# First piece from rows that are not normalised, second piece by chunks, modulation rows spread out

## The edit

The first piece is made from x times scale alone, neither normalised nor shifted. VectorE multiplies its results by the root of each token (RCOL) and adds the shift's product with the weights (SHOUT0), a row that TensorE makes with 16 small products, before ScalarE puts them away. The squares are added up on VectorE and summed in one product for each half of the tokens. x arrives in four parts between the modulation pieces. The second piece is also taken by chunks, into PG and PM, with its own normalised and shifted rows, which overwrite the first ones. Modulation pieces 2 and 4 go from TensorE to VectorE, piece 6 the other way, and pieces 8 to 23 are spread over later stages.

```diff
-ADA_PE = (0, 1, 2, 3, 4, 5, 7)
-STREAM = [("ada", 0), ("w", 0)] + [("ada", e) for e in range(1, 8)] + [("w", 1)] + [("ada", e) for e in range(8, 11)]
-STREAM += [("w", 2)] + [("ada", e) for e in range(11, 14)] + [("w", 3), ("ada", 14), ("ada", 15), ("w", 4), ("w", 5), ("ada", 16), ("w", 6)]
-STREAM += [("w", 7), ("ada", 17), ("ada", 18), ("w", 8), ("ada", 19), ("w", 9), ("ada", 20), ("w", 10), ("ada", 21), ("w", 11)]
-STREAM += [("ada", 22)] + [("w", n) for n in range(12, 17)] + [("ada", 23)] + [("w", n) for n in range(17, 20)]
+ADA_PE = (0, 1, 3, 5, 6, 7)
+STREAM = [("ada", 0), ("w", 0)] + [("ada", e) for e in range(1, 8)] + [("w", 1), ("w", 2), ("ada", 8), ("w", 3), ("ada", 9), ("w", 4)]
+STREAM += [("w", 5), ("ada", 10), ("w", 6), ("w", 7), ("ada", 11), ("ada", 12), ("w", 8), ("ada", 13), ("ada", 14), ("w", 9)]
+STREAM += [("ada", 15), ("ada", 16), ("w", 10), ("ada", 17), ("w", 11), ("ada", 18), ("w", 12), ("ada", 19), ("w", 13), ("w", 14)]
+STREAM += [("w", 15), ("ada", 20), ("w", 16), ("ada", 21), ("w", 17), ("ada", 22), ("ada", 23), ("w", 18), ("w", 19)]
+ROWS_BEFORE = {("ada", 0): 0, ("ada", 2): 1, ("ada", 4): 2, ("ada", 5): 3}
 STREAM += [("w", n) for n in range(20, NP)]
 
 
-ADA_OUT = {8: 1.1, 9: 1.2, 10: 1.3, 11: 1.4, 12: 1.6, 13: 1.7, 14: 2.1, 15: 2.9, 16: 4.5, 17: 5.5, 18: 6.9, 19: 7.5,
-           20: 8.8, 21: 9.4, 22: 9.7, 23: 17.0}
+ADA_OUT = {8: 2.1, 9: 2.9, 10: 4.5, 11: 5.5, 12: 6.9, 13: 7.5, 14: 7.8, 15: 8.8, 16: 8.9, 17: 9.4, 18: 9.7, 19: 10.2,
+           20: 14.9, 21: 15.9, 22: 16.9, 23: 17.0}
...
+        SQ = [at(f"SQ{k}", o, [P, T]) for k, o in enumerate((vo_at, ss_at, wk + 36 * 1024, pxo_at))]
+        SQ_OF = ((0, 1), (2, 3), (1, 3), (2, 3))
+        SHR0, SHROWS0 = at("SHR0", q_at + 4096, [P, KD, NLR]), at("SHROWS0", q_at + 5120, [P, 256])
+        PICKS0, RCOL, SHOUT0 = at("PICKS0", q_at + 6144, [P, P]), at("RCOL", q_at + 6656, [P, 8]), at("SHOUT0", q_at + 2048, [P, 256])
+        SCALED = at("SCALED", wk + 20480, [P, 8, 256])
...
+        SECOND = [[PG[:, 0:HALF], PG[:, HALF:T], PM[:, 0:HALF], PM[:, HALF:T]][u // 2][:, u % 2 * 256:u % 2 * 256 + 256] for u in range(8)]
...
-            for j in range(4):
-                sp.dma_start(XT[:, 2 * j:2 * j + 2, :], xt[:, 2 * j:2 * j + 2, :]).then_inc(x_ld[j], 16)
             for s, e in enumerate(STREAM):
+                if e in ROWS_BEFORE:
+                    j = ROWS_BEFORE[e]
+                    sp.dma_start(XT[:, 2 * j:2 * j + 2, :], xt[:, 2 * j:2 * j + 2, :]).then_inc(x_ld[j], 16)
...
+            def chunk_products(p, k, part_of):
+
+                s, to = slice(k * 256, k * 256 + 256), SECOND if p else FIRST
+                w = part(LO, slot_of(p), s.start, s.stop) if part_of == "lo_w" else high_cols(p, s.start, s.stop)
                 if part_of == "hi":
-                    pe.wait_ge(h_hi, k + 1)
-                    pe.wait_ge(first_hi, 1)
-                    if k >= 4:
-                        pe.wait_ge(hi_done, 1)
-                if part_of == "lo_w":
+                    pe.wait_ge(h_hi, p * KD + k + 1)
+                    if p == 0:
+                        pe.wait_ge(first_hi, 1)
+                    if p or k >= 4:
+                        pe.wait_ge(hi_done, p + 1)
+                if part_of == "lo_w" and p == 0:
                     pe.wait_ge(first_lo, k // 4 + 1)
+                if part_of == "lo_w" and p:
+                    weights(p)
                 if part_of == "lo_h":
-                    pe.wait_ge(h_lo, k + 1)
+                    pe.wait_ge(h_lo, p * KD + k + 1)
                 for u in range(8):
-                    pos, to = PIECES[0]["units"][u][1], FIRST[u]
+                    if p and k == 0 and part_of == "hi" and u == 4:
+                        pe.wait_ge(row_read, 3)
+                        for h in range(2):
+                            pe.matmul(PM[:, h * HALF:(h + 1) * HALF], ONES, ZERO[:, :], start=True, stop=False)
+                    pos = PIECES[p]["units"][u][1]
                     c = slice(pos * P, pos * P + P)
                     end = part_of == "lo_h" and k == KD - 1
-                    last = pe.matmul(to, HS[:, KD + k if part_of == "lo_h" else k, c], w, start=False, stop=(end and u % 2 == 1))
+                    last = pe.matmul(to[u], HS[:, KD + k if part_of == "lo_h" else k, c], w, start=False, stop=(end and u % 2 == 1))
                     if end:
                         last.then_inc(unit_done, 1)
-
+                if p == 0 and part_of == "lo_h":
+                    pe.sem_inc(first_used, 1)
+
+            def square_sums():
+
+                for h in range(2):
+                    pe.wait_ge(sq_pair, 7 + h)
+                    pe.matmul(PG[:, h * HALF:(h + 1) * HALF], ONES, SQ[0][:, h * HALF:(h + 1) * HALF], start=True, stop=True
+                              ).then_inc(sq_used, 1)
+
+            def first_shift():
+
+                pe.wait_ge(row_in, 1)
+                pe.wait_ge(sum_read, len(ADA_PE))
+                for m in range(2):
+                    for k in range(KD):
+                        g, c = slice(NLR * (k % 4), NLR * (k % 4) + NLR), (k * 256, k * 256 + 256)
+                        w = part(LO, slot_of(0), *c) if m else high_cols(0, *c)
+                        last = pe.matmul(PM[g, HALF + 256:T], SHR0[:, k, :], w.bitcast(F32), start=(m == 0 and k < 4),
+                                         stop=(m == 1 and k >= 4))
+                last.then_inc(row_sum, 1)
+            def first_rows():
+
+                pe.wait_ge(rstd1, 2)
+                for n in range(8):
+                    pe.matmul(PM[:, 8 + n:9 + n], RSTD[:, n * P:(n + 1) * P], IDENT[:, 0:1], start=True, stop=True)
+                pe.wait_ge(row_read, 1)
+                pe.matmul(PM[:, HALF:HALF + 256], PICKS0[:, :], SHROWS0[:, :], start=True, stop=True).then_inc(row_sum, 1)
...
-            for _ in range(3):
-                pe.matmul(BANK[0][:, 0:256], ONES, ZERO[:, 0:256], start=False, stop=False)
-            modulation_sums(1)
             for k in range(KD):
-                first_products(k, "hi")
-                if k + 1 in ADA_PE:
+                chunk_products(0, k, "hi")
+                if k == 0:
+                    modulation_sums(1)
+                if k in (2, 5, 6):
                     modulation_columns(k + 1)
-                first_products(k, "lo_w")
-                if k + 2 in ADA_PE:
-                    modulation_sums(k + 2)
-                first_products(k, "lo_h")
+                chunk_products(0, k, "lo_w")
+                if k == 0:
+                    modulation_columns(1)
+                if k == KD - 1:
+                    first_shift()
+                chunk_products(0, k, "lo_h")
+                if k == 1:
+                    modulation_sums(3)
+                if k == 4:
+                    modulation_sums(5)
+                    modulation_columns(5)
+                    square_sums()
+                    modulation_sums(6)
+                if k == 5:
+                    modulation_sums(7)
             pe.wait_ge(mod_read, len(ADA_PE))
+            first_rows()
+            for h in range(2):
+                pe.matmul(PG[:, h * HALF:(h + 1) * HALF], ONES, ZERO[:, :], start=True, stop=False)
+            for k in range(KD):
+                chunk_products(1, k, "hi")
+                chunk_products(1, k, "lo_w")
+                chunk_products(1, k, "lo_h")
...
+            squares(0)
             for k in range(KD):
-                act.wait_ge(xs_ready, k + 1)
                 act.wait_ge(scl_ready, k + 1)
-                shift, scale = MOD[:, k:k + 1], SCL[:, 0, k:k + 1]
-                own(act, F(HS[:, k, :], XT[:, k, :], ACT.Identity, bias=shift, scale=scale), h_hi)
-                if k + 1 in ADA_PE:
-                    modulation_rows(k + 1)
-                F(XT[:, k, :], XT[:, k, :], ACT.Identity, bias=shift, scale=scale).then_inc(h_full, 1)
+                own(act, F(HS[:, k, :], XT[:, k, :], ACT.Copy, scale=SCL[:, 0, k:k + 1]), h_hi)
                 if k == 0:
-
+                    modulation_rows(1)
                     act.wait_ge(raw_ld[slot_of(0)], 16 * NTH_LOAD[("w", 0)])
                     F(high_cols(0, T, COLS), RAW[slot_of(0)][:, T:], ACT.Copy).then_inc(hi_done, 1)
-                if k == 6:
-                    high_part(1)
+                if k == 1:
+                    squares(1)
+                if k == 2:
+                    modulation_rows(3)
+                if k == 3:
+                    squares(2)
+                if k == 4:
+                    squares(3)
+                    modulation_rows(5)
+                if k == 5:
+                    token_roots()
+                if k in (5, 6):
+                    modulation_rows(k + 1)
+            for h in range(2):
+                c = slice(h * HALF, (h + 1) * HALF)
+                F(RSTD[:, c], RSTD[:, c], ACT.Exp, scale=-0.5).then_inc(rstd1, 1)
+            high_part(1)
+            act.wait_ge(row_sum, 1)
```

(205 more changed lines are left out.)

## The program it belongs to

```
mod = silu(c) @ w_ada + b_ada                       # 6 vectors of 1024
shift1, scale1, gate1, shift2, scale2, gate2 = split(mod)
h = rmsnorm(x, norm1_w) * (1.0 + scale1) + shift1   # rmsnorm(x, w) = x * rsqrt(mean(x*x) + eps) * w
p = h @ w_in                                        # values, gates, keys, queries of three mixers
# neighbourhood attention, gated linear attention, HGRN2; gated merge; out projection; FFN; final RMSNorm
```

## Where the time went without the edit

| | |
|---|---|
| time, median of 3 runs | 562.55 us (562.07 to 562.97) |
| the profiled execution | 562.73 us, span 560.9 us (slowest core; 556.1 to 560.9) |
| TensorE busy (matmul) | 534.2 us, 95% of the span |
| VectorE busy | 405.2 us, 72% |
| ScalarE busy | 328.3 us, 59% |
| DMA | 117.37 MB, mean 209 GB/s |
| TensorE busy tenths in the first 8 of 40 slices (14 us each) | 6 6 9 9 9 9 9 9 |
| DMA in the first 8 slices, GB/s | 220 345 344 209 240 230 280 91 |

### Its profile

One profiled execution on the slowest core, in us unless ns is written; L12 is line 12 of the kernel. 1 busy time (PEld: TensorE's weight loads), 2 busy tenths in 40 slices (PEclk: granted clock), 3 DMA queues, 4 the chain that ended last, 5 costly groups with the idle time before them and its releaser, 6 DMA issues.

```text
span 560.9 us, 9599 instructions; the slowest of 8 cores (556.1 to 560.9 us)
## 1 busy us (share of the span) xinstructions
PE 534.2 (95%) x3820; PEld 474.4 (85%) x3820; DVE 405.2 (72%) x632; ACT 328.3 (59%) x431; POOL 30.1 (5%) x32
## 2 busy tenths in 40 slices
PE   6699999999999999989999999999999999999995
PEld 4278898888858998988999899788988778999995
DVE  3587965999784663786565944766879478999894
ACT  5576733342225832754736336777995268888861
POOL 0000000000000000001556300000000000000000
PEclk9999999999999999999999999999999999999999
DMA  8996777241241506408822228996887999999931
GB/s 220 345 344 209 240 230 280 91 160 37 76 152 51 211 1 201 175 1 229 301 76 76 76 76 233 338 312 222 286 289 241 335 355 351 345 341 344 343 137 37
DMA packets 28323, 117.37 MB, mean 209 GB/s; under 512 B 2152, under 2 KB 14328, under 8 KB 16120
## 3 DMA queue, kind: packets, MB, share of 16 engines
q1 hardware_dynamic: 28280, 116.77, 61.9%
HBM read 116.23 MB, written 0.53 MB: 208 GB/s over the span
## 4 chain that ended last, share of the span: by engine, by line
PE 61%; DVE 12%; ACT 12%; DMA 10%; issue 4%; SPq 1%; ACTq 0%; DVEq 0%
PE BANK L621 42%; DMA RAW<-in_stream 10%; PE PG L640 4%; ACT HI L1019 3%; DVE LO L567 3%; PE PM L785 2%; PE PG L798 2%; PE PG L842 2%; DVE XB L1579 2%; PE PG L815 1%; PE BANK L695 1%; ACT XT L1055 1%; ACT HS L1052 1%; DVE HS L1424 1%; DVE PX L1491 1%
## 5 line engine op out<-in xcount | busy, mean ns | idle before, releaser
L567 DVE TENSOR_TENSOR LO<-RAW,HI 128x2048 fp32r<-128x2048 f32 (+1 forms) x73 | 162.2, 2231 | 29.6 <-ACT HI L1019 28.1
L621 PE MATMUL BANK<-HI,HS 128*128 128x256 f32 x880 | 162.2, 286 | 1.8 <-DVE LO L567 1.4
L1019 ACT ACTIVATE HI<-RAW 128x2048 fp32r<-128x2048 f32 x72 | 136.0, 1893 | 29.5 <-DMA RAW<-in_stream 20.3
L621 PEld LDWEIGHTS BANK<-HI,HS 128*128 128x128 f32 x880 | 136.7, 191 | 4.8 <-issue 2.4
L621 PE MATMUL BANK<-LO,HS 128*128 128x256 f32 x440 | 124.4, 283 | 0.0
L621 PE MATMUL BANK<-HS,HI 128*128 128x512 f32 (+1 forms) x384 | 110.7, 366 | 1.2 <-DVE LO L567 1.2
L621 PEld LDWEIGHTS BANK<-LO,HS 128*128 128x128 f32 x440 | 84.1, 191 | 0.0
L621 PEld LDWEIGHTS BANK<-HS,HI 128*128 128x128 f32 x384 | 69.7, 188 | 11.8 <-DVE LO L567 1.4
L621 PE MATMUL BANK<-HS,LO 128*128 128x512 f32 (+1 forms) x192 | 69.6, 362 | 0.0
L1375 DVE CUSTOM_DVE_ANT_0 RAW<-RAW,CB 128x1024 f32<-128x1024 f32 x34 | 41.6, 1225 | 16.8 <-DMA RAW<-in_stream 15.7
L621 PE MATMUL BANK<-HI,H2H 128*128 128x256 f32 x168 | 48.5, 289 | 0.7 <-DVE H2L L1707 0.7
(11 more groups left out here) (304 smaller groups left out, 808.1 us busy)
## 6 DMA issues: line engine op xcount, KB each, us to landing
RAW<-in_stream SPq DMA_DIRECT2D x100, 1024.0 KB, 12.1
XT<-in_xt SPq DMA_DIRECT2D x4, 1024.0 KB, 12.2
BIAS<-in_bias SPq DMA_DIRECT2D x8, 320.0 KB, 8.3
RAW<-in_stream SPq DMA_DIRECT2D x2, 512.0 KB, 5.6
G<-gate_rows SPq DMA_DIRECT2D x2, 512.0 KB, 6.0
CSTG<-in_cst SPq DMA_DIRECT2D x1, 640.0 KB, 5.6
XO<-in_xo SPq DMA_DIRECT2D x1, 512.0 KB, 11.9
NF<-in_nfin SPq DMA_DIRECT2D x1, 512.0 KB, 11.9
```

The source lines that it names most:

```text
L567: ins = engine.tensor_tensor(part(LO, k, *c), part(RAW, k, *c), high_cols(p, *c).bitcast(F32), ALU.subtract)
L621: last = pe.matmul(to, l, r, start=(begins and k == 0 and m == 0), stop=(ends and k == n - 1 and m == 2))
L1019: F(high_cols(p, 0, width), part(RAW, k, 0, width), ACT.Copy).then_inc(hi_done, 1)
```

## Expected

TensorE runs without a gap from 63.33 us, so only the opening before it can win: first piece 8 us sooner, much given back, second near 85 instead of 87, a gain of 2 us; 560.4 us, range 555.5 to 564.5.

## On the chip

Slower: a run takes 7.9% more time than it did.

The kernel before took 562.42 us (562.07 to 562.97), the changed one 606.59 us (606.22 to 607.44), four executions of each: ratio 1.0786, 95% interval 1.0768 to 1.0805. It is 44.2 us slower.

What follows compares the result with a forecast made beforehand.

Steps and rivals of the forecast that it cites:

- the price of the moved pieces: Stages after the opening: six modulation rows of 2.45 us each have moved there.
- its way to the other side: Decay and level stages: evacuations in arrears and moved rows make TensorE wait 4 to 5 us, 565 us; slower 0.31.
- 54 to 55 us: Opening: end of the first piece, 8 us sooner than before.
- the last landing: Opening: modulation piece 7 lands near 46.7 us; sums, scale, root, one scaling, one low chunk and last products follow.
- keep pace with the transfers: Opening: the chunk chain, some 4.5 us a chunk before, can now keep up with DMA at 3.0 us a megabyte.
- DMA did as forecast: Opening: DMA already moves 345 GB/s, 3.0 us a megabyte, with the total up to modulation piece 7 unchanged.
- near 85: Opening: end of the second piece, a gain of 2 us.
- the pace was TensorE's own: Second piece: goes at TensorE's 2.9 us a chunk, against 2.5 on the two vector engines.
- The costs that the forecast listed: Opening, TensorE: about 4 us idle, four zeroings of about 1 us each, 16 shift products (2.1), row turns (1.8).
- the 4 idle us: Before the second piece's first chunk: root, normalising, scaling, high and low part in turn leave TensorE idle about 4 us.
- 8 us won and 6 given back: Opening: first piece ends 8 us sooner, much is given back, and the second piece's end gains 2 us.
- The evacuations in arrears: After the second piece: ScalarE has sixteen evacuations in arrears.

## Review

### Why the prediction was wrong

It said 560.4 us, a gain of 2; measured were 606.59, a loss of 44.2.

**The main cause is the relay of ring slots in the GLA stages, made by spreading the modulation pieces.** The step of the prediction that failed is the price of the moved pieces: 2.45 us of VectorE time each. What they cost was the wait for their landing: four ring slots serve weights and modulation pieces alike in these stages, a slot is filled again only when its piece is used up, and VectorE takes its work in order. In the changed kernel, on a core at full clock, VectorE and ScalarE stood 4.8, 6.0 and 8.9 us for landings between 219 and 249 us, VectorE reached the second block of gate logarithms 23.3 us later than before, and TensorE waited 11.9 us in one piece for a bank. With the new places alone, in the old kernel, the time rose by 16.0 us (589.27 to 605.28). With modulation pieces 13 to 19 left out of the changed kernel its ratio to the old one was 1.0067 where the full change had 1.0455 (in another series), while leaving them out of the old kernel gave only 0.27%. The prediction had waits of TensorE behind the moved rows as its way to the other side, with 4 to 5 us in the decay and level stages. It named neither the landings nor the GLA stages, and 16 us were measured with the new places alone. These 16 us and the 4 to 6 of the opening (below) leave 5 to 7 of the change's 27, with figures of two series set side by side, that come only with both together; the runs don't take them apart.

**The granted clock was no term of the sum.** In the first comparison the old kernel's cores had mean clocks of 0.997 to 0.999. In all four executions of the changed kernel at least six of its eight cores had 0.924 to 0.934. In the profiled one, cores 2 to 7 had a granted 0.81 from 130 to 293 us, and the slowest took 603.6 us where core 1, at 1.00 there, took 587.9: 15.7 us more. So about 15 of the 44 us go with that clock. In two later series, on two chips, the old kernel itself took 583.8 and 589.3 us, and beside the former the unedited change cost 27.1 us, near the 29.1 us of that core 1. So the change's own cost is 27 to 29 us. The Trainium skill, "TensorE: Matmul & The Clock Gate", Part 1, describes a peak-current limit at 13/16 of the clock, for a whole die, once three of its cores run dense matmuls. The level agrees with the 0.81 here, its conditions only in part: the old kernel ran at 1.00 with TensorE busy 96% of the time on all eight cores, and cores 0 and 1 kept 1.00 beside 2 and 3 of their die. What brought the level on with the change, in the first comparison, stays open: in its trace the level follows, within ten us, a TensorE idle stretch of 3.5 us on all cores (between 117 and 123 us) and 0.50 behind it until some 127, which is an order in time and no proof. It is not enough by itself: when the unedited change ran on another chip, TensorE waited 3.0 to 3.5 us there and had the half clock behind it, and then all eight cores had 1.00 from 130 to 170 us. The attempts to bring about or to remove such a stretch ran in series that showed 0.81 anyway.

**The first piece did not end at 54 to 55 us but at 61.2.** The forecast let the last landing set it, with one chunk of products left behind it. What set it, on core 3 of the changed kernel, was VectorE, busy 9 of the 10 us from 30 to 40. Four passes of the sum of squares (5 us) and the rows of a modulation piece that TensorE took before (2.9 us) stand in its fixed order ahead of the scale of chunk 5, which comes at 45.95 us; then the root (1.4 us) goes first on ScalarE. So three chunks were left, and TensorE worked on them, on the shift product (1.86 us) and on the last modulation sums without a gap from 49.2 to 61.2 us. The chain was meant to keep pace with the transfers, and was given more of VectorE's time. DMA did as forecast (339 GB/s).

**The second piece ended at 89.6 us, not near 85**, against 86.4 before. The row turns, zeroings and first products took TensorE from 61.2 to 66, and then the pace was TensorE's own, 23.6 us, as forecast. The costs that the forecast listed (4 us idle, four zeroings of 1 us, 2.1 and 1.8) add up to 11.9 us, of which its sum took 6; the 4 idle us did not come, as TensorE was busy all of the 4.80 us from 61.2 to 66. What the forecast had as 8 us won and 6 given back was 1.6 won and 4.8 given back.

**The evacuations in arrears were foreseen and are there.** ScalarE put the sixteen units away between 87.5 and 99.4 us. It could not begin sooner: the first piece's results were done at 61.2 us, but VectorE multiplied them by the root only from 86.9 us on, behind its work for the second piece. ScalarE took up the first HGRN2 head at 100.7 us instead of 92.1, and TensorE waited 3.5 us for the decayed keys at 118 us. On the core at full clock these 3.5 us, 2.5 us of lag from the two pieces before and 1.6 us of half clock behind the wait make the 7.6 us that it lagged from 128 to 190 us. It is the smaller share: with pieces 13 to 19 left out the changed kernel, new opening and all, was 4.4 us over the old one, or some 6 with the 1.7 us that leaving them out gives in itself.

### What to carry to other kernels

A piece of work that is fed through a shared ring is not priced by its busy time. Before moving it, ask when its slot comes free, when its successor can then be asked for and land (here 5 to 9 us, the longest behind another megabyte that stood ahead of it in the stream), and what stands behind it in the fixed order of the engine that consumes it; two such pieces in a row become a relay. And when an early stage is short of one engine (VectorE, 9 of 10 us busy), a reordering that hands that engine more sums cannot bring the stage's last product forward, however early the data is there.

### What the runs showed of the hardware that was not expected

The same kernel took 562.4, 583.8 and 589.3 us in three series, the last two on different chips. In the first, TensorE's granted clock was 1.00 with TensorE of all eight cores 96% busy; in the others kernels that hardly differ from it had stretches at 0.81, from some 5 us to over 50 us long. In the first series the changed kernel had 0.81 for most of 163 us on six cores of the profiled execution, while the remaining two, on the same die as two of them, never showed it. On another chip the same kernel, with a stall of 3.0 to 3.5 us in the same place, had 1.00 on all eight cores right behind it, from 130 to 170 us. VectorE copied a 128x1024 f32 tile in SBUF in 0.72 us (three in 2.15 us), where adding two such tiles took 1.22 us.
